# Rows loaded transposed and normalised in place, in place of TensorE transposes, for 14 of 16 tiles

## The diff under test

From the third tile on the scaled rows are no longer transposed on the chip. A second input, `x_turned`, holds the same x with channels on partitions, and is loaded tile by tile (1 MB) into one buffer `xT`. The reciprocal root of each row still comes from the row-wise `x`. GpSimd splits it in two bfloat16 parts spread over 128 columns (`rsb`), TensorE multiplies both parts with the identity, so that each partition gets all 256 row factors (`rb`), ScalarE copies that out (`rrow`), and VectorE multiplies eight blocks of `xT` by the channel's gain and the row's factor into `hTs`, in four pieces of two blocks (`hx`). `rb` stands first in the tile's filler and the `hx` pieces follow in its first third; `sq` moves one tile ahead. Two buffers in place of four serve the rows of x from the third tile on.

```diff
@@ -147,6 +147,8 @@
     def build(self):
         nc = self.nc
         self.x = self.din("x", [NTOK, D])
+        self.x_turned = self.din("x_turned", [128, NTL * 8 * TT])
+        self.g_mix_col = self.din("g_mix_col", [128, 8])
         self.w_in = self.din("w_in", [128, 8 * N_IN])
         self.w_up = self.din("w_up", [DFF, 2048])
         self.w_down = self.din("w_down", [DFF, D])
...
@@ -227,6 +229,7 @@
                 late = [self.sb(f"late{k}", [128, 4096], BF16) for k in range(2)]
                 pieces = [[self.AR[:, 16384 + k * 4096:20480 + k * 4096] for k in range(2)], [x[:] for x in late]]
                 self.CR = [[x.rearrange("p (g n) -> p g n", g=2) for x in pieces[s]] for s in range(NSEQ)]
+                self.xT = late[0][:].bitcast(F32)
                 self.alloc_x(2, self.X + [late[0][:, i * 2048:(i + 1) * 2048].bitcast(F32) for i in range(2)])
                 self.gmix, self.hT0 = late[1][:, 0:2048].bitcast(F32), late[1][:, 2048:4096].rearrange("p (k n) -> p k n", k=8)
                 self.pass_a()
...
@@ -327,11 +330,16 @@
         gen = banks[0:3]
         pin, po, pk = banks[3], banks[4:6], banks[6]
         wr = self.AR[:].rearrange("p (i k n) -> p i k n", i=6, k=8)
+        spread = psb[:].bitcast(F32)
         wkv = [self.KV0[:, 0:4096].rearrange("p (k n) -> p k n", k=8), self.sb("wkvB", [128, 8, 280], BF16)]
         early = [self.KV0[:, 4096 + i * 1024:5120 + i * 1024] for i in range(4)]
         wga = self.WG[:].rearrange("p (h k n) -> p h k n", h=2, k=8)
         wro = self.WO[:].rearrange("p (h k n) -> p h k n", h=2, k=8)
         gmix = self.gmix
+        gcol = self.sb("gcol", [128, 8], F32)
+        xT = self.xT.rearrange("p (k n) -> p k n", k=8)
+        rsb = [[self.sb(f"rs{sub}{part}", [128, 128], BF16) for part in range(2)] for sub in range(2)]
+        rrow = self.sb("rrow", [128, TT], F32)
         gng = self.sb("gng", [128, 8], F32)
         dmt = self.sb("dmt", [128, 512], F32)
         xi = self.sb("xi", [128, 512], F32)
...
@@ -366,7 +374,7 @@
 
 
         def project(t):
-            out = [("tr", t, 0), ("tr", t, 1)]
+            out = [("tr", t, 0), ("tr", t, 1)] if t < 2 else [("rb", t)]
             out += [("q", t, 0), ("k", t, 0), ("q", t, 1), ("k", t, 1)]
             out += [("v", t, 0, 0), ("v", t, 0, 1), ("zt", t, 0), ("g", t, 0, 0), ("g", t, 0, 1)]
             out += [("v", t, 1, 0), ("v", t, 1, 1), ("zt", t, 1), ("g", t, 1, 0), ("g", t, 1, 1)]
...
@@ -386,23 +394,19 @@
         for t in range(NTL):
             fill = []
             new = project(t + 1) if 1 <= t < NTL - 1 else []
-            if new:
-                fill += [("sq", t + 1, 0), ("sq", t + 1, 1)]
-            fill += [("key", t, 0)]
-            if t >= 2:
-                fill += [("rot", t - 1, 1)]
-            fill += [("val", t, 0), ("val", t, 1)]
+            hx = [("hx", t + 1, i) for i in range(4)] if new else []
             if t == 1:
-                fill += [("rot", t - 1, 1)]
-            if new:
-                fill += [("xn", t + 1, 0)]
-            fill += [("key", t, 1)]
-            if new:
-                fill += [("xn", t + 1, 1)]
+                fill += [("sq", 2, 0), ("sq", 2, 1), ("key", t, 0), ("val", t, 0), ("val", t, 1)] + new[0:1] + hx[0:2] + [("rot", 0, 1)] + hx[2:4] + [("key", t, 1)]
+            elif t >= 2:
+                fill += new[0:1] + [("key", t, 0)] + hx[0:1] + [("rot", t - 1, 1), ("val", t, 0)] + hx[1:2] + [("val", t, 1)] + hx[2:4] + [("key", t, 1)]
+            else:
+                fill += [("key", t, 0), ("val", t, 0), ("val", t, 1), ("key", t, 1)]
+            if 1 <= t and t + 2 < NTL:
+                fill += [("sq", t + 2, 0), ("sq", t + 2, 1)]
 
             ya = [("ya", t - 1, cc) for cc in range(4)] if t >= 1 else []
             if t < NTL - 1:
-                fill += ya[0:1] + new[0:1] + ya[1:3] + new[1:2] + ya[3:4] + [("ga", t, 0)] + new[2:] + [("ga", t, 1)]
+                fill += ya + [("ga", t, 0)] + new[1:] + [("ga", t, 1)]
             else:
                 fill += ya[0:3] + [("pos", t, 0, 0)] + ya[3:4] + [("pos", t, 0, 1), ("ga", t, 0), ("pos", t, 1, 0), ("ga", t, 1), ("pos", t, 1, 1)]
             fill += [("rot", t, 0), ("ga", t, 2), ("ga", t, 3)]
...
@@ -426,9 +430,11 @@
         gi = ordinals(order, *GEN)
         gen_act = running(order, GEN, {"q": 1, "k": 1, "v": 1, "g": 1, "ga": 1, "key": 1, "val": 1, "hid": 1, "cmp": 1})
         gen_dve = running(order, GEN, {"q": 1, "g": 1, "ya": 1, "pos": 1})
-        ti = ordinals(order, "tr", "rot", "zt")
-        tr_act = running(order, ("tr", "rot", "zt"), {"tr": 1})
-        tr_dve = running(order, ("tr", "rot", "zt"), {"rot": 1, "zt": 1})
+        TURN = ("tr", "rb", "rot", "zt")
+        ti = ordinals(order, *TURN)
+        tr_act = running(order, TURN, {"tr": 1, "rb": 1})
+        tr_dve = running(order, TURN, {"rot": 1, "zt": 1})
+        hi = ordinals(order, "hx")
         ki = ordinals(order, "kv")
 
         s_act, s_dve, s_pool = self.sem("r_act"), self.sem("r_dve"), self.sem("r_pool")
...
@@ -463,7 +470,10 @@
                 pe.wait_ge(s_td, tr_dve[ti[lab] - 1])
 
             def h_ready(t):
-                pe.wait_ge(s_ta, tr_act[ti[("tr", t, 1)]])
+                if t < 2:
+                    pe.wait_ge(s_ta, tr_act[ti[("tr", t, 1)]])
+                else:
+                    pe.wait_ge(s_hx, hi[("hx", t, 3)])
 
             pe.wait_ge(s_const, 16)
             for lab in order:
...
@@ -476,6 +486,13 @@
                     tr_bank(lab)
                     for kc in range(8):
                         ins = eng.transpose(out=psb[:, kc * 128:(kc + 1) * 128], in_=xn[k % 2][:, kc * 128:(kc + 1) * 128], identity=ident[:])
+                    ins.then_inc(s_tr, 1)
+                elif kind == "rb":
+                    pe.wait_ge(s_rb, 2 * t - 2)
+                    tr_bank(lab)
+                    for sub in range(2):
+                        for part in range(2):
+                            ins = eng.matmul(spread[:, sub * 128:(sub + 1) * 128], lhsT=rsb[sub][part][:], rhs=ident[:], start=(part == 0), stop=(part == 1), skip_group_check=True)
                     ins.then_inc(s_tr, 1)
                 elif kind in ("q", "k"):
                     hh = lab[2]
...
@@ -614,15 +631,21 @@
                     act.wait_ge(s_gen, gi[lab])
                 if kind == "sq":
                     k = 2 * t + lab[2]
-                    act.wait_ge(s_x[k % 4], 16 * (k // 4 + 1))
+                    if t < 2:
+                        act.wait_ge(s_x[k], 16)
+                    else:
+                        act.wait_ge(s_x[k % 2], 16 * (k // 2))
+                        act.wait_ge(s_rb, k - 4)
                     act.wait_ge(s_sq, k)
-                    eng.activation(out=junk[:], in_=xt[k % 4][:], func=AF.Square, scale=1.0 / 32, accum_out=ss[k % 4][:]).then_inc(s_sq, 1)
+                    eng.activation(out=junk[:], in_=xt[k if k < 4 else k % 2][:], func=AF.Square, scale=1.0 / 32, accum_out=ss[k % 4][:]).then_inc(s_sq, 1)
+                elif kind == "rb":
+                    act.wait_ge(s_tr, ti[lab])
+                    if t >= 3:
+                        act.wait_ge(s_hx, hi[("hx", t - 1, 3)])
+                    eng.copy(out=rrow[:], in_=spread[:, 0:TT]).then_inc(s_ta, 1)
                 elif kind == "tr":
                     sub = lab[2]
                     act.wait_ge(s_tr, ti[lab])
-                    if t >= 2:
-                        act.wait_ge(s_gen, gi[("ga", t - 2, 3)])
-                        act.wait_ge(s_h[b], 16 * (t // 2))
                     eng.copy(out=hTs[b][:, :, sub * 128:(sub + 1) * 128], in_=psb[:].rearrange("p (k j) -> p k j", k=8)).then_inc(s_ta, 1)
                 elif kind == "q":
                     hh = lab[2]
...
@@ -714,6 +737,15 @@
                     if k >= 2:
                         dve.wait_ge(s_tr, ti[("tr", (k - 2) // 2, k % 2)])
                     eng.scalar_tensor_tensor(out=xn[k % 2][:], in0=xt[k % 4][:], scalar=ss[k % 4][:, 0:1], in1=gmix[:], op0=ALU.mult, op1=ALU.mult).then_inc(s_xn, 1)
+                elif kind == "hx":
+                    piece = lab[2]
+                    dve.wait_ge(s_xT, 16 * (t - 1))
+                    dve.wait_ge(s_ta, tr_act[ti[("rb", t)]])
+                    dve.wait_ge(s_gen, gi[("ga", t - 2, 3)])
+                    dve.wait_ge(s_h[b], 16 * (t // 2))
+                    for kc in (2 * piece, 2 * piece + 1):
+                        ins = eng.scalar_tensor_tensor(out=hTs[b][:, kc, :], in0=xT[:, kc, :], scalar=gcol[:, kc:kc + 1], in1=rrow[:], op0=ALU.mult, op1=ALU.mult)
+                    ins.then_inc(s_hx, 1)
                 elif kind == "q":
                     hh = lab[2]
                     dve.wait_ge(s_xi, 16)
...
@@ -810,6 +842,14 @@
                     pool.wait_ge(s_sq, k + 1)
                     pool.settle(eng.tensor_scalar(out=ss[k % 4][:], in0=ss[k % 4][:], scalar1=EPS, scalar2=None, op0=ALU.add))
```

(52 more changed lines are left out.)

## What the kernel has to compute

```python
h = rmsnorm(x, norm_mix)                 # y = x * rsqrt(mean(x*x) + 1e-6) * g, per row
proj = h @ w_in                          # 1024 -> 6424 columns: retention q,k,v,g; sparse attention q,k,v; gates
y_a = retention(rq, rk, rv, rg, ret_gn_g) @ w_ret_o
y_b = nsa(nq, kcr, vcr, ksl, vsl, kwn, vwn, ngate, ...) @ w_nsa_o
x = x + (sigmoid(ga) * y_a + sigmoid(gb) * y_b) @ w_out
x = x + conv_ffn(rmsnorm(x, norm_ffn), w_up, conv_w, conv_b, w_down)
return rmsnorm(x, norm_final)
```

## The kernel as it stood

| | |
|---|---|
| median of 3 runs | 2429.57 us (2418.69 to 2430.5) |
| profiled execution, its own time | 2417.4 us |
| span of the slowest core in it | 2415.9 us (8 cores: 2412.1 to 2415.9) |
| granted TensorE clock, mean of a core | 0.995 to 0.998 |
| TensorE busy over the span | 2352.6 us (97%) |
| VectorE busy | 1382.7 us (57%) |
| ScalarE busy | 1323.8 us (55%) |
| GpSimd busy | 371.7 us (15%) |
| HBM read, written | 182.28 MB, 82.35 MB |

### Profiler output for the unedited kernel

One profiled execution on the slowest core, in us unless ns is written; L12 is line 12 of the kernel. 1 busy time (PEld: TensorE's weight loads), 2 busy tenths in 40 slices (PEclk: granted clock), 3 DMA queues, 4 the chain that ended last, 5 costly groups with the idle time before them and its releaser, 6 DMA issues. The chain is left out here.

```text
span 2415.9 us, 60872 instructions; the slowest of 8 cores (2412.1 to 2415.9 us)
## 1 busy us (share of the span) xinstructions
PE 2352.6 (97%) x20984; PEld 1742.1 (72%) x20984; DVE 1382.7 (57%) x3109; ACT 1323.8 (55%) x3151; POOL 371.7 (15%) x539
## 2 busy tenths in 40 slices
PE   6999999999999899999999999999999999999998
PEld 4778777778878666766667666777777777777776
DVE  2445445445444566676766665666666655555565
ACT  3445445445444777777777774444444444444444
POOL 1112112111111222222323231000000000000000
PEclk9999999999999999999999999999999999999999
DMA  9955655736428423223222227511111111111110
GB/s 183 173 113 92 108 114 90 111 93 103 93 74 207 124 69 104 86 89 98 63 87 66 81 72 243 168 45 45 45 45 50 49 45 45 45 45 45 44 45 36
DMA packets 189851, 213.38 MB, mean 88 GB/s; under 512 B 113968, under 2 KB 159152, under 8 KB 185552
## 3 DMA queue, kind: packets, MB, share of 16 engines
q1 hardware_dynamic: 185872, 171.63, 24.9%
q0 software_dynamic: 3680, 37.87, 12.4%
HBM read 182.28 MB, written 82.35 MB: 110 GB/s over the span
## 5 line engine op out<-in xcount | busy, mean ns | idle before, releaser
L1568 ACT ACTIVATE s_pe<-psf 128x512 bf16<-128x512 f32 x824 | 442.4, 601 | 123.8 <-PE psf L1474 81.7
L1929 PE MATMUL psf<-s_wdn,s_uT 128*128 128x512 bf16 x1408 | 306.5, 379 | 0.0
L1951 ACT COPY psf<-s_halo 128x2 f32<-128x2 f32 x308 | 50.2, 163 | 376.0 <-PE psf L1917 373.2
L1929 PEld LDWEIGHTS psf<-s_wdn,s_uT 128*128 128x128 bf16 x1408 | 137.7, 98 | 162.7
L1998 DVE SCALAR_TENSOR_TENSOR s_t<-psf,s_cw,s_t 128x256 f32<-128x256 f32 x352 | 169.5, 481 | 88.0 <-ACT s_t L1954 85.0
L1961 ACT ACTIVATE s_ge<-s_t,s_cb 128x256 f32<-128x256 f32 x352 | 178.7, 508 | 54.1 <-DVE s_t L1999 53.1
L1999 DVE SCALAR_TENSOR_TENSOR s_t<-psf,s_cw,s_t 128x256 f32<-128x256 f32 x352 | 170.3, 484 | 37.8 <-DVE s_t L1998 1.4
L1954 ACT ACTIVATE s_t<-psf,s_cw 128x256 f32<-128x256 f32 x352 | 169.1, 480 | 0.5
L1489 PEld LDWEIGHTS bank<-s_VS,s_pe 128*128 128x128 bf16 x2176 | 123.2, 97 | 60.3 <-issue 4.7
L1722 POOL TENSOR_TENSOR s_ONS<-s_ONS,s_ft 128x256 f32<-128x256 f32 x128 | 97.3, 760 | 383.6 <-DVE s_ft L1675 383.6
L2006 DVE TENSOR_TENSOR s_uT<-s_ge,psf 128x256 bf16<-128x256 f32 x352 | 144.7, 411 | 7.6 <-ACT s_ge L1961 7.1
(11 more groups left out here) (297 smaller groups left out, 4886.6 us busy)
## 6 DMA issues: line engine op xcount, KB each, us to landing
s_xt<-x SPq DMA_DIRECT2D x32, 512.0 KB, 3.4
x_scr<-s_xt SPq DMA_DIRECT2D x32, 512.0 KB, 4.0
wup_scr<-w_up POOLq DMA_DIRECT2D x16, 704.0 KB, 13.9
s_X<-x SPq DMA_DIRECT2D x16, 512.0 KB, 21.4
s_late<-x SPq DMA_DIRECT2D x16, 512.0 KB, 21.2
ma_scr<-s_maT SPq DMA_DIRECT2D x16, 512.0 KB, 15.7
s_maTN<-ma_scr SPq DMA_DIRECT2D x32, 256.0 KB, 4.5
s_WO<-x_scr SPq DMA_DIRECT2D x16, 512.0 KB, 6.5
```

The costliest lines, as they stand in the source:

```text
L1568: eng.activation(out=pe_[(p - 1) % 7][:], in_=scb[(p - 1) % 3][:, :], func=AF.Exp, scale=0.125).then_inc(s_exp, 1)
L1929: ins = eng.matmul(pd[:, :], lhsT=uT[:, fc, sub * 128:(sub + 1) * 128], rhs=wdn[:, fc, half * 512:(half + 1) * 512], start=(fc == 0), stop ...
```

## Expected

The prediction took TensorE to bound the kernel in the steady tiles. Removing 224 transposes and adding 56 spreading products at 76 ns each saves 12.8 us: 2429.6 - 12.8 = 2417 us, range 2402 to 2433 us.

## On the chip

New time over old: 1.0192, so slower.

The changed kernel takes 2468.13 us (median of 4 runs, 2466.66 to 2469.04), the kernel before, timed beside it, 2430.03 us. The ratio is 1.0192, 95% interval 1.0171 to 1.0213: slower by 1.9%.

The account below looks back on a forecast made before the run.

Parts of the forecast that it names:

- That TensorE is the limit: Steady tiles: TensorE is busy 200.00 and 199.66 of 200 us at a granted clock of 1.00.
- That work taken from its queue comes off the end: TensorE, steady tiles: 224 transposes removed, 56 spreading products added, 76 ns each, saving 12.8 us.
- That what moves between the other engines does not count, as long as it arrives in time: Steady tiles: VectorE's extra 0.8 us per tile is hidden, as it is busy about 98 us in 200.
- That the danger is the transposed load: 1 MB more per tile into one buffer, about 30 to 35 us to load; expected in time, little to spare.
- The strongest way to the other side: Load late among weight copies, VectorE stands, TensorE loses about 2 us in each of 13 tiles: 2443 us; slower 0.11.

## Afterwards

### Why the prediction was wrong

**The main cause.** The kernel became 1.9% slower (ratio 1.0192; 2468.13 against 2430.03 us) because the change reordered the work around a TensorE that had no slack. In the profile one core lost 30.5 us before the third tile (tile 2) and 22.2 us from there to the end of tile 15, a stretch of 605.9 us before.

The second loss is shown outright. In each steady tile TensorE waits 1.0 us for the transpose bank ahead of the spreading product (`rb`), and 1.2 us for a VectorE eviction of an output product (`ya`) that had slipped behind a normalisation product. Moving the spreading product earlier took that stretch from 628.1 to 613.5 us (ratio 1.0138), moving the one eviction forward took it to 611.1 us (ratio 1.0133), and both moves together, with four row buffers, took it to 596.8 us, each with all of the new work in place. The two savings, 14.5 and 17.0 us, make 31.5, and both moves together gave 31.3.

The first loss is in the main the chain of tile 1; 7.0 of the 30.5 us stood already at the first retention product of all, which starts at 67.5 to 70.4 us before over the eight cores and at 67.2 to 75.2 us after. The sums of squares stand a tile earlier and two buffers serve the rows of x in place of four, so ScalarE stood 15.4 us on a load and TensorE 17.7 us behind it. With those two sums put late, and nothing else changed, tile 2 started at 140.9 to 147.3 us over the eight cores, against 161.1 to 169.5 in the changed kernel and 137.4 to 140.7 before; the ratio did not fall (1.0227), since the wait for rows came back in tile 2 on five cores and the spreading product there waited 7.2 us for GpSimd. With four buffers alone no core waited for rows, TensorE's wait fell to 4.5 us and the ratio to 1.0149, but tile 2 still started 9 to 16 us late, where it had been 22 to 31. So the buffers are about half of that loss. With four buffers, both moves and the 4 KB load of the column gains taken out of the count of the constants, the ratio was 1.0024.

**That TensorE is the limit** was right, 200 of 200 us busy, and it is why the rest failed: at that point each microsecond of wait is a microsecond of time.

**That work taken from its queue comes off the end** was right, and its size was off. The forecast divided a busy time of 15.75 us by 208 transposes and took 76 ns each, 12.8 us in all. But the 15.75 us are 26 groups of eight at 0.61 us, and a group's busy time counts the tail of its last product, which overlaps with what follows. TensorE's timeline of the kernel before, on core 1, shows eight transposes and what came next:

```profile
376.14 0.61 PE L478 MATMUL psbA<-s_ident,s_QX 128*128 128x128 bf16 x8
376.59 0.38 PE L594 MATMUL psf<-s_v,s_kz 128*128 128x256 bf16 x2
```

From start to start eight of them cost 0.45 us, 56 ns each, so the removal is worth 168 x 56 ns = 9.4 us. With the waits gone the stretch from tile 2 to tile 15 was 9.1 us shorter than before; it holds 13 of the 14 tiles, for which the same working gives 8.7. The Trainium skill (TensorE: Matmul & The Clock Gate, "Wait — 56ns, not 53.3ns?") states 55.6 ns from start to start for 128 columns at the full clock; the trace agrees.

**That what moves between the other engines does not count, as long as it arrives in time,** was the step that failed. It was judged by how busy they are, VectorE 98 of 200 us. VectorE is no busier after (99.9 of 200), and was idle for 3.5 us just ahead of the eviction that TensorE waited for. An engine that runs its list in order is late by what stands in front in the list, not by its load. The Trainium skill (Trainium Architecture — The Big Picture, "Inside one NeuronCore") says that each engine has its own instruction stream and meets the others only through semaphores; here the trace shows a ScalarE wait for rows pass to VectorE and on to TensorE in that way.

**That the danger is the transposed load** named the wrong load. The 1 MB of transposed rows lands in 8.0 us in the steady tiles and is never waited for there. In the changed kernel VectorE waits for no transposed rows on any core. The row loads, which the forecast did not look at, had lost two of their four buffers while their use came a tile earlier. The fear was not empty, though: once the four buffers asked for twice as many rows at the start of tile 1, and both moves were made and the column gains were loaded apart, VectorE waited 6.7 to 15.8 us for the transposed rows there on five of eight cores.

**The strongest way to the other side** came nearest, with about 2 us of TensorE lost in each of 13 tiles; the two moves gave 31.3 us back, 2.4 per tile. But that it met the size is luck, since it named a late load as the cause, and it priced the start at nothing. It was given a chance of 0.11.

**What stays open.** With four buffers, both moves and the gains loaded apart, tile 2 still starts 10.9 us late on core 0. TensorE waits there 4.5 us for the output eviction behind the normalisation product in tile 1, 2.5 us at a spreading product for GpSimd, and 1.3 and 1.0 us for evictions of the transposed retention output; the rest is probably the lower granted clock around these waits (0.84 in 100 to 120 us, 1.00 before). With the sums of tile 3 put late in place of the four buffers, the 4.5 us wait is absent and tile 2 starts at 140.2 to 144.4 us, but the 7.2 us wait for GpSimd follows. No run had the late sums and the four buffers together, and none separated the late transposed load from the rest, so how much the extra 1 MB costs at the start is not shown.

### What to carry to other kernels

Where one engine has no idle time, a label moved in a shared order is a change of its own: list for each product what must be emptied before it, and find where that eviction stands in the other engine's list. Slots dealt out by count shift everything behind them when a label without work for the busy engine is put in. When a buffer is taken away, look at the loads that used it, and at the fullest stretch of the transfers, not only at the load that is new. And price a matmul from start to start, not by the busy time of its group.

### What the runs showed of the hardware

A wait of TensorE can cost more than its length. After the 17.7 us idle, at a granted clock of 0.50, the lower of its two levels, products of 256 columns ran at 3.57 us for 16, against 1.91 at 1.00; in 142 to 150 us the clock was 0.99 again.

A clock can also stay down on single cores. On cores 0 and 1 of the run with the late sums it was 0.81 through 200 to 300 us, and 1.00 on core 2: 724 products on core 0 against 820 in 100 us. The waits by themselves do not explain it: cores 0 and 1 had waited 7.2 and then 7.6 and 9.6 us in tile 2, and cores 3, 4 and 6 of the same run, with 7.2 and then 8.8 to 12.2 us, were at 1.00 there. In two other executions of the same kernel the mean clock of every core was 0.991 or more, against 0.981 and 0.979 on these two. What held it down, none of the runs shows.

A small load can be late in a full stretch: the 4 KB of column gains, counted with the constants, took 42.1 us from issue to landing. A VectorE product that waits on that count stood 16.4 us, and the first retention product came 7.0 us later than before (75.23 against 68.19 us on core 5). How much of that is the gains' load is not shown: with the gains counted so, that product came on core 5 at 67.85 to 75.23 us in five kernels, with the gains loaded apart at 66.09 and 67.57 us in two, and in the kernel before, which has no such load, at 67.49 to 70.36 us over the eight cores. The Trainium skill (DMA: Bandwidth & Descriptors, "Issuing engines are not separate DMA queues") says that transfers of all issuing engines interleave on the same 16 DMA engines; the trace agrees, as in the first 100 us on core 5 GpSimd's loads took 74% of the 16 engines' time and SyncE's 24%, together 0.98.
